# Eight-core backbone kernel: another order for norms, mask tables and first loads, and attention's dense half groups on both sides of the values' matmuls

### What does this kernel compute?

```python
def _layer(x, cond, attend, ...):
    mod = (jax.nn.silu(cond) @ w_mod + b_mod)[:, None, :]
    sh1, sc1, g1, sh2, sc2, g2 = jnp.split(mod, 6, axis=-1)
    h = x * (1 + sc1) + sh1
    q, k, v, u, bg, cg, ga, gc = jnp.split(h @ w_in, SPLIT_POINTS, axis=-1)
    attn = _merge_heads(attend(_heads(q), k, v)) @ w_attn_proj
    conv = (bg * _short_conv(cg * u, conv_w, conv_b)) @ w_conv_proj
    mix = (jax.nn.sigmoid(ga) * attn + jax.nn.sigmoid(gc) * conv) @ w_o
    x = _layer_norm(ALPHA * x + g1 * mix, ln1_g, ln1_b)
    h = x * (1 + sc2) + sh2
    f = jnp.square(jax.nn.relu(h @ w1 + b1)) @ w2 + b2
    x = _layer_norm(ALPHA * x + g2 * f, ln2_g, ln2_b)
    return x, k, v
```

### Which lines change?

The first norm of a layer sums tile 0 after two output channels of `wo` for tile 1 instead of four, and half of tile 0 is normalised beside that tile; ScalarE's copies and squares (`ybys`) of a tile come after the modulation instead of between it. The second norm's sums of the last tile move from the first to the second tile of keys and values of the next layer. Half of the tables for the second pair of heads move from the queries into attention's first pair. The first layer takes the next layer's modulation matmuls four half items later, with the first four weight loads issued earlier in every layer. At the start, x waits for the values' weights. In the last layer the final scale and shift move from GpSimd to ScalarE. In attention one dense half group stays ahead of the values' matmuls, and any others of the beat go behind.

```diff
-MOD_AT = 4
+MOD_AT = (8, 4, 4, 4)
+LOADS_AT = ((3, 5, 11, 13), (5, 7, 13, 15), (5, 7, 13, 15), (5, 7, 13, 15))
@@ norm_blocks
-    blocks = [("wo", n) for n in range(2, nt)] + [("w1", 0), ("w1", 1)]
+    blocks = [("wo", n) for n in range(1, nt)] + [("w1", 0), ("w1", 1)]
...
+    return dict(zip(blocks, [(j, 4 * h) for j in range(nt) for h in range(2)]))
@@ norm_chunks
+    half = norm_blocks(nt).get(block)
+    first = 4 if block == ("wo", 1) else 0
+    return [(half[0], half[1] + c - first)] if half and first <= c < first + 4 else []
@@ PE: next layer's keys and values
-                kv(l, t, nk, n == len(kvt) - 1, full_tiles(l - 1)[-1] if n == 0 and l else None)
+                kv(l, t, nk, n == len(kvt) - 1, full_tiles(l - 1)[-1] if n == 1 and l else None)
@@ PE: attention
                     mm.then_inc(*sig("pe_out", ("psg", "s", l, b)))
-                    for kind, i, j, half in between[b]:
...
+                    dense(between[b][:1])
                 if b >= 2:
...
                         mm.then_inc(*sig("pe_out", ("p_read", l, b - 2)))
+                if b < len(steps):
+                    dense(between[b][1:])
@@ PE: wo
-                if norm is not None and oc == 4:
+                if norm is not None and oc == (2 if norm == 0 else 4):
                     ln_sums(l, 1, norm)
@@ ACT: queries, attention
-                    if n < 4:
-                        load_em(l, 1, 2 * hp + n)
+                    if hp == 2 and n < 4:
+                        load_em(l, 1, n)
...
-                    if 1 <= hp < 3:
-                        at_b = b - starts[hp]
-                        if at_b % 2 == 0 and at_b < 16:
-                            load_em(l, hp + 1, at_b // 2)
+                    if hp < 3:
+                        n = (b - starts[hp]) // 2 + (4 if hp == 0 else 0)
+                        if (b - starts[hp]) % 2 == 0 and n < 8:
+                            load_em(l, hp + 1, n)
@@ ACT: modulated, last layer
+                e.activation(out=xt(t)[:, c, :], in_=xt(t)[:, c, :], func=AF.Identity, bias=cst("l2b", l * 8 + c),
+                             scale=cst("l2g", l * 8 + c)).then_inc(*sig("act_out", ("x_next", l, 2, t, c)))
@@ ACT: mlp
             for n, t in enumerate(tiles):
+                if n == 1:
+                    rstd(l, 1, tiles[0])
+                for c in range(8):
+                    norm_beside(("wo", n), c)
+                if n >= 2:
+                    rstd(l, 1, tiles[n - 1])
                 for c in range(8):
                     ybys(l, 1, t, c)
-                    norm_beside(("wo", n), c)
-                if n:
-                    rstd(l, 1, tiles[n - 1])
@@ ACT: ln_tail
-                if n == 1:
-                    rstd(l, 2, tiles[-1])
                 for c in range(12):
+                    if n == 1 and c == 4:
+                        rstd(l, 2, tiles[-1])
@@ DVE: mlp
-                    if n and c == 5:
+                    if n and c == (3 if n == 1 else 5):
                         ln_chain(l, 1, tiles[n - 1])
@@ POOL: loads
-            for k in range(-4, 0):
-                mod_half(l, k + 5)
+            for j in range(4):
+                mod_half(l, MOD_AT[l] + j)
...
+                if k in LOADS_AT[l]:
+                    n = LOADS_AT[l].index(k)
+                    (load_w1, load_w2)[n % 2](2 + n // 2)
+                if k >= 3:
+                    mod_half(l, MOD_AT[l] + 1 + k)
@@ SP: first loads
-                    e.wait_ge(*at("w", "k", 0, kh))
+                    e.wait_ge(*at("w", "v", 0, kh))
```

More of the change, by code:

```diff
@@ L200, in norm_blocks @@
 def norm_blocks(nt):
-    blocks = [("wo", n) for n in range(2, nt)] + [("w1", 0), ("w1", 1)]
+    blocks = [("wo", n) for n in range(1, nt)] + [("w1", 0), ("w1", 1)]
     for k in range(nt - 1):
         blocks += [("w2", k), ("w1", k + 2)]
[L206 to L210, removed]
+    return dict(zip(blocks, [(j, 4 * h) for j in range(nt) for h in range(2)]))
 def norm_chunks(nt, block, c):
[L215 to L218, removed]
+    half = norm_blocks(nt).get(block)
+    first = 4 if block == ("wo", 1) else 0
+    return [(half[0], half[1] + c - first)] if half and first <= c < first + 4 else []
 def mod_halves(l, k):
-    j = k - MOD_AT
+    j = k - MOD_AT[l]
     return (j // 2, j % 2) if l + 1 < DEPTH and 0 <= j < 24 else None
@@ L254, in kv @@
             sums(l - 1, 2, norm)
+            scratch(l - 1, 2, norm)
         for i in range(n // 128):
@@ L258, in kv @@
                 R["sc"].take("v", l, t, i)
-        if norm is not None:
-            scratch(l - 1, 2, norm)
     for l in range(DEPTH):
@@ L270, in plan @@
         for n, (t, nk) in enumerate(kvt):
-            kv(l, t, nk, full_tiles(l - 1)[-1] if n == 0 and l else None)
+            kv(l, t, nk, full_tiles(l - 1)[-1] if n == 1 and l else None)
         for hp in range(4):
@@ L321, in plan @@
             for oc in range(8):
-                if n and oc == 4:
+                if n and oc == (2 if n == 1 else 4):
                     sums(l, 1, tiles[n - 1])
@@ L564, in attention, with dense @@
                 e.wait_ge(*at("v_in", l, by))
+            def dense(units):
+                for kind, i, j, half in units:
+                    if kind == "mod":
+                        mod_half_group(0, j, half)
+                    else:
+                        z_group(kind, l, i, j, dict(zt)[j], half, i == 0 and j == 0 and half == 0, i == 3 and j == zt[-1][0])
             for b in range(len(steps) + 2):
@@ L863, in modulated @@
             k, names = (3, ("h2", l, t)) if which == 1 else (0, ("h", l + 1, t))
+            e.wait_ge(*at("x_norm", l, which, t, c))
             if which == 2 and l + 1 == DEPTH:
+                e.activation(out=xt(t)[:, c, :], in_=xt(t)[:, c, :], func=AF.Identity, bias=cst("l2b", l * 8 + c),
+                             scale=cst("l2g", l * 8 + c)).then_inc(*sig("act_out", ("x_next", l, 2, t, c)))
                 return
-            e.wait_ge(*at("x_norm", l, which, t, c))
             e.activation(out=HM[:, c, tok(t)], in_=xt(t)[:, c, :], func=AF.Identity, bias=der(k + 1, t, c),
@@ L910, in mlp @@
                 if g == 3:
+                    for c in range(4 if n >= 2 else 0):
+                        modulated(l, 2, tiles[n - 2], c if end else 4 + c)
                     for c in range(8):
                         ybys(l, 2, t, c)
-                        if n >= 2 and c < 4:
-                            modulated(l, 2, tiles[n - 2], c if end else 4 + c)
                     if n:
@@ L1317, in affine @@
                     g, b = cst("l2g", l * 8 + c), cst("l2b", l * 8 + c)
-                    after = ("h", l + 1, t, c) if l + 1 < DEPTH else ("x_norm", l, 2, t, c)
+                    after = ("h", l + 1, t, c)
                 e.wait_ge(*at(*after))
@@ L1402, in gpsimd_program @@
                     load_in(l + 1, w)
-            for t in tiles:
-                affine(l, 2, t)
+                for t in tiles:
+                    affine(l, 2, t)
     def sync_program(e):
```

### Where does the old version spend its time?

One profiled execution on the slowest core, in us unless ns is written; L12 is line 12 of the kernel. 1 busy time (PEld: TensorE's weight loads), 2 busy tenths in 40 slices (PEclk: granted clock), 3 DMA queues, 4 the chain that ended last, 5 costly groups with the idle time before them and its releaser, 6 DMA issues.

```text
span 3839.9 us, 62622 instructions; the slowest of 8 cores (3812.5 to 3839.9 us)
## 1 busy us (share of the span) xinstructions
PE 3515.5 (92%) x21076; PEld 1774.6 (46%) x21392; DVE 1981.8 (52%) x3364; ACT 1527.6 (40%) x2482; POOL 476.2 (12%) x612
## 2 busy tenths in 40 slices
PE   4979998899988899899997999899998899989995
PEld 1434554555553355455553345445554335545553
DVE  2333748444563464744463445574446346484447
ACT  1475136211465712521164841431145671352123
POOL 1000003101020000311111000131012000031003
PEclk9999999999999999999998999999999999999997
DMA  9766415655154344465328343155535444242201
GB/s 220 167 123 130 67 23 73 82 75 77 22 173 109 71 105 72 69 93 85 57 47 240 90 105 61 30 85 82 87 56 178 119 98 93 43 66 45 44 1 77
DMA packets 220338, 339.64 MB, mean 88 GB/s; under 512 B 10112, under 2 KB 184192, under 8 KB 215424
## 3 DMA queue, kind: packets, MB, share of 16 engines
q0 software_dynamic: 178560, 178.80, 33.1%
q1 hardware_dynamic: 41472, 156.81, 12.8%
HBM read 455.64 MB, written 58.72 MB: 134 GB/s over the span
## 4 chain that ended last, share of the span: by engine, by line
PE 76%; DMA 8%; DVE 6%; issue 4%; ACT 3%; POOL 1%; SPq 0%; another core or an unknown queue 0%; DVEq 0%; ACTq 0%; POOLq 0%
PE PS L499 68%; DMA X<-mtab 5%; PE PS L604 4%; PE PS L579 2%; DVE X L1197 2%; DVE X L1163 1%; DMA kT_out<-SCR 1%; DMA RG<-w_in 1%; DVE X L1200 1%; PE PS L514 1%; PE PS L666 1%; PE PS L665 1%; DMA v_out<-SCR 1%; ACT X L771 1%; DMA SCR<-w_mod 0%
## 5 line engine op out<-in xcount | busy, mean ns | idle before, releaser
L499 PE MATMUL PS<-HM,RG 128*128 128x512 bf16 (+4 forms) x6474 | 1303.7, 347 | 121.1 <-DVE SCR L1175 31.6
L499 PEld LDWEIGHTS PS<-HM,RG 128*128 128x128 bf16 x6624 | 621.1, 98 | 710.8 <-issue 205.4
L875 ACT ACTIVATE ZB<-PT 128x512 bf16<-128x512 bf16 (+2 forms) x544 | 304.0, 561 | 966.8 <-DVE PT L1208 934.5
L1163 DVE SCALAR_TENSOR_TENSOR X<-PS,DER,X 128x512 f32<-128x512 f32 (+2 forms) x680 | 449.2, 666 | 456.8 <-PE PS L499 454.1
L1208 DVE TENSOR_SCALAR PT<-PS,CST 128x512 bf16<-128x512 f32 (+2 forms) x544 | 359.9, 667 | 352.7 <-PE PS L499 347.5
L499 PE MATMUL PS<-ZB,GK 128*128 128x512 bf16 (+2 forms) x2139 | 406.0, 347 | 12.1 <-DVE X L1163 4.2
L835 ACT ACTIVATE PT<-PS 128x512 bf16<-128x512 f32 (+1 forms) x272 | 144.5, 531 | 540.4 <-PE PS L499 521.6
L499 PE MATMUL PS<-ZB,RG 128*128 128x512 bf16 (+2 forms) x1610 | 327.7, 348 | 1.5 <-issue 0.2
L499 PEld LDWEIGHTS PS<-ZB,GK 128*128 128x128 bf16 x2176 | 209.4, 98 | 199.4 <-issue 15.1
L817 ACT ACTIVATE GK<-PS 128x1024 bf16<-128x1024 f32 (+2 forms) x248 | 233.6, 967 | 81.3 <-PE PS L579 81.0
L848 ACT ACTIVATE HM<-X 128x512 bf16<-128x512 f32 (+2 forms) x272 | 150.2, 552 | 241.1 <-PE PS L499 113.4
(11 more groups left out here) (119 smaller groups left out, 3581.1 us busy)
## 6 DMA issues: line engine op xcount, KB each, us to landing
X<-mtab SPq DMA_DIRECT2D x128, 448.0 KB, 5.2
RG<-w_in POOLq DMA_DIRECT2D x72, 512.0 KB, 13.8
SCR<-w_mod POOLq DMA_DIRECT2D x54, 512.0 KB, 8.1
RG<-w POOLq DMA_DIRECT2D x48, 512.0 KB, 9.1
GK<-w POOLq DMA_DIRECT2D x48, 512.0 KB, 18.2
xs<-X SPq DMA_DIRECT2D x9, 2048.0 KB, 8.4
X<-xs SPq DMA_DIRECT2D x9, 2048.0 KB, 20.8
QB<-w POOLq DMA_DIRECT2D x32, 512.0 KB, 11.1
```

The lines of the kernel that those rows point to most:

```text
L499: mm = e.matmul(ps(*name)[:, 0:n], lhsT=lhs(w, kc), rhs=rhs(w, kc), start=(kc == 0), stop=(kc == nk - 1))
L875: e.activation(out=HID[k % 2][:, fc, 0:TN[t]], in_=pt("w1", l, g, t, fc)[:, 0:TN[t]], func=AF.Square).then_inc(*sig("act_out", ("ff", l, g ...
L1163: e.scalar_tensor_tensor(out=xt(t)[:, oc, :], in0=ps(*name)[:, 0:TN[t]], scalar=der(kind, t, oc), in1=xt(t)[:, oc, :], op0=ALU.mult, op1=A ...
```

### What were the times without the change?

| what | value |
|---|---|
| median time | 3826.63 us |
| profiled execution, time / span of its slowest core | 3841.43 / 3839.9 us |
| busy: PE / DVE / ACT / POOL | 3515.5 / 1981.8 / 1527.6 / 476.2 us |
| mean granted TensorE clock over the eight cores | 0.975 to 0.979 |
| chain that ended last | PE 76%, DMA 8%, DVE 6%, issue 4%, ACT 3% |

### What happened to the run time?

The kernel needs nearly the same time, 0.22% less.

The kernel after takes 3820.69 us in the median against 3826.88 us for the kernel before, each over 16 runs; the ratio is 0.9978 with a 95% interval of 0.9969 to 0.9986. It is a little faster, and 59 us above the forecast of 3762 us. Some executions of every kernel here ran with a lowered clock on one die (four of the cores) or on both: the two medians hold them, the ratios leave them out, and the times given for the experiments are those of the other executions.

What follows compares the result with a forecast made beforehand. TensorE was taken to bound the kernel, busy 3515.5 of 3839.9 us; gains of 105 us together, less some 40 us for newly created waits, led to 3762 us, between 3710 and 3810.

Steps and rivals of the forecast that it cites:

- some 40 us aside: Whole kernel: some 40 us taken off the 105 us of gains for waits that the change's moves create.
- the sums at the layers' ends, 20 us of gain: Layers' ends: sums one tile later let VectorE clear its backlog before freeing two PSUM banks; 20 of 56.7 us gained.
- The first norms, 8 us net: Four first norms, where VectorE is busier than TensorE (35.84 against 30.54 of 40 us): 8 us net gained.
- The way to the other side: First norm: `ybys` waits for the modulation behind VectorE; 70 us lost over four layers, time about 3840 us.
- The late modulation weights, 14 us of 15.2: TensorE's waits on late modulation weights cost 15.2 us, of which 14 us would go.
- The queries, 12 us: Queries' evictions behind table loads cost 24.6 us; moving half of those loads into attention gains 12 us.
- The dense halves, 18 us: Attention: dense halves wait 32.3 us for bank 7; 18 us gained, some of the wait reappearing behind ScalarE.
- Start and end, 5 us: The kernel's start and the last scale and shift: about 5 us gained.
- The clock, 28 us: Windows with gaps, clock at 0.83 or 0.91: 28 us gained over all of them.

### Why was the prediction wrong?

**The outcome.** I forecast 3762 us, between 3710 and 3810; it is 3820.69 us, 0.22% below the kernel before. The main cause: of the forecast gains, 105 us, only three came, about 40 us together, and a fourth, counted as a gain, was a loss that ate about half of them. Running the modulation's new order and the last scale and shift alone made the first layer's MLP 14.0 us shorter and the end 5.8 us. The queries, where the moved tables are the edit, became 20.7 us shorter over three layers (the tables weren't run alone). Against that, moving the second norm's sums one tile on made keys and values 18.7 us longer; with that move alone undone, the time was 0.9928 of the kernel before instead of 0.9978, about 19 us less: 3798 to 3800 us, inside my range. Without the modulation's order and the last scale and shift, the rest came to 1.0014 of the kernel before. I had set some 40 us aside for waits that the moves create, and the stages that grew did so by about 30 us in all (18.7 us here, 10.3 us in the MLPs, 1.4 us in the first norms); it is the gains that were too large.

**The step that failed: the sums at the layers' ends, 20 us of gain.** TensorE stood 56.7 us for the two PSUM banks that the norm's chain on VectorE holds, and I took 20 us of it for time that a later sum would give back, since VectorE would have worked off its backlog by then. The wait did shrink, to 7.8 us. But the wait was not the price: with the sums alone put back it was 30.7 us again, and the kernel about 19 us faster. In a wait of this kind the engine named is only the one that came last. The traces show what came next. The chain needs scratch from the ring of buffers that stages keys and values on their way out, and one tile later its slot was held by keys whose store SyncE issues behind a spill and two tables. At the end of the third layer VectorE stood 24.9 us for it, against 6.1 us before, ScalarE 10.2 us behind VectorE, and both evicted the next keys and values late. There the first two tiles of keys and values became 3.0 us shorter together, the third and fourth 11.6 us longer. I had read the order on PSUM banks and never followed the ring through the diff. That the move cost is shown by undoing it; that the ring's slot is the whole way is not, because the later `rstd` was undone with it.

**The first norms, 8 us net.** They got 1.4 us longer in all. The way to the other side that I named, ScalarE's squares behind the modulation, with 70 us at stake, did come in part: TensorE stands 37.2 us for them in 59 waits on core 4. But it was no extra loss either. The squares replaced VectorE's chain as what came last, and in the second layer the stage took 87.9 us where it had taken 87.8 us. With the squares taken beside the modulation again, the third tile's output projection became 7 us shorter, the blocks behind it gave that back with 3 us on top, and the time was 0.9989 of the kernel before, no better than the change's 0.9978. Each tile's sums need its residual from VectorE, then eight copies and squares on ScalarE, and the chain again on VectorE; what bounds the sum of these isn't settled, only that neither order of ScalarE shortens it.

**The late modulation weights, 14 us of 15.2.** Right: 14.0 us with that part alone in the first layer's MLP. In the full change 3.8 us of it are lost in the same MLP, and the other MLPs grow by 6.5 us together. The growth lies in blocks near the MLP's end that hold the second norm's sums: in the second layer the last block of `w2` went from 12.7 to 15.4 us, and with the modulation's order and the last scale and shift alone it stayed at 12.7. There the change has an edit that neither the forecast nor the diff as it is printed shows: ScalarE's copies and squares follow the modulation in the second norm too.

```diff
                 if g == 3:
+                    for c in range(4 if n >= 2 else 0):
+                        modulated(l, 2, tiles[n - 2], c if end else 4 + c)
                     for c in range(8):
                         ybys(l, 2, t, c)
-                        if n >= 2 and c < 4:
-                            modulated(l, 2, tiles[n - 2], c if end else 4 + c)
```

That this edit costs the 10.3 us is likely by its place; it was not run by itself.

**The queries, 12 us.** Under-sized: 20.7 us over three layers. The wait on the evictions went almost whole, from 24.6 to 0.9 us on core 4, where I had taken half. And the clock came back: in the queries at the end of the second layer, where TensorE had stood 11.7 us for evictions, the granted clock was 0.79 before and 0.98 after, and TensorE's busy time fell from 28.2 to 25.7 us.

**The dense halves, 18 us.** Nothing that shows: with all halves ahead of the values' matmuls, in one execution, attention takes 624.7 us, with the split 624.9 us. The split shortened the halves' wait for PSUM bank 7, through which all of them go, from 32.4 to 13.9 us, and the values' matmuls' wait for ScalarE's reading of the sums grew from 14.5 to 25.6 us. I had allowed for some of it; it was nearly all.

**Start and end, 5 us.** The end brought 6.8 us. At the start the values' weights come earlier and the second tile of x later: the first tile of keys and values fell from 25.5 to 16.3 us and the second rose from 18.8 to 30.4 us; the start in all took 151.6 us against 152.5.

**The clock, 28 us.** It was counted on top of the other terms, though it can only follow where gaps close. Over core 4's span it went from 0.976 to 0.980; what that gave as a whole was not measured by itself.

### What carries over to other kernels?

A wait in a profile names what came last, so a gain is what remains until the next thing would have come, and that has to be looked up for each wait before its time is added to a sum. When an operation moves in one engine's program, follow every ring from which it takes a buffer: here a move made for two PSUM banks changed which staged store the chain waited for, and undoing it alone made the change worth 0.7% instead of 0.2%. In order to find the paying part of a bundle, cut both kernels into the same stages and compare them core by core; the stages that repeat within 1 us decide more than a median over few runs.

### What did the runs show of the hardware?

GpSimd's scale and shift slowed VectorE. At the end of the last layer VectorE makes two passes over each chunk; with GpSimd at work beside it, the second took 1.07 us in the kernel before (start us, us, engine, line, operation):

```profile
3810.80 1.07 POOL L1320 TENSOR_SCALAR X<-X,CST 128x512 f32<-128x512 f32 x1 [0.71 <-DVE X L1200]
3811.33 1.07 DVE L1200 TENSOR_TENSOR X<-X,SCR 128x512 f32<-128x512 f32 x1
3812.33 0.68 DVE L1197 TENSOR_TENSOR X<-X,SCR 128x512 f32<-128x512 f32 x1
```

In the kernel after, with that work on ScalarE, it took 0.69 us:

```profile
3781.07 0.81 ACT L867 ACTIVATE X<-X,CST 128x512 f32<-128x512 f32 x1 [0.58 <-DVE X L1206]
3781.68 0.69 DVE L1206 TENSOR_TENSOR X<-X,SCR 128x512 f32<-128x512 f32 x1
```

The forecast gave no mechanism for this move; most of the 6.8 us by which the end became shorter is VectorE's. On core 4 its second passes there took 16.3 us before for 19 of them and 10.3 us after for 18. With the scale and shift back on GpSimd the end took 36.6 us again, as before. The Trainium skill says on its page "SBUF — State Buffer", in the section "SBUF: two separate sides", that VectorE and GpSimd share a pair of ports as an exclusive lock, which an instruction of VectorE with two SBUF inputs needs against one of GpSimd that reads SBUF. The trace agrees in direction, with 1.07 against 0.69 us; the records of the two overlap by about half a microsecond, so it doesn't show a full block.
